# Two matmul jobs merged or re-split, a first tile converted by itself, and a reordered end, in a fp32 streaming encoder kernel on one core

## The chip, the cores and the metric

One Trainium2 chip, one core. The metric is the time of one execution on the device in microseconds (us), as the median of several runs. The trace is of one further execution.

## What is computed

A two-layer encoder step on 512 prompt tokens (one new stream) and 8 sample streams of 16 tokens, model width 2048, all in fp32:

```python
h_n = rmsnorm(h, g_mix);  z = h_n @ w_in            # six parts of 1024 columns: u, gp, q, k, v, gr
pooled = trailing_mean(u, windows 2/4/8/16) - u     # four groups of 256 channels
y_pool = (pooled[group] @ w_pool[group]) * pool_scale * silu(gp)
S_new  = S * chunk_decay + (k * k_decay)^T @ v      # retention, 4 heads, per stream
o      = (scores * D) @ v + (q * q_decay) @ S;  o = groupnorm(o) * g_gn * silu(gr)
h = h + concat(y_pool, o) @ w_out
h = h + sigmoid(rmsnorm(h, g_ple) @ w_pg) * (p @ w_ple)
# after two layers: y = rmsnorm(h, g_final); outputs also the pooling history and all states S
```

## The kernel before

Every large product is written as three fp32r products: each operand is split into a leading part (`hi`, a ScalarE copy that rounds) and a residue (`lo`, a VectorE subtraction), and TensorE adds hi*hi, lo*hi and hi*lo in PSUM. A `mm` on unsplit fp32 tiles stands in the trace as two matmul records, each with two passes; a fp32r one is a single record.

**Streams.** TensorE runs 40 streams (`stream`, L1264), 20 a layer: for each of 4 heads `uq`, `kv` and `gt` (gates), then 4 of `w_out`, then 4 of `w_pg`. A stream goes over 16 k-steps `s` of 128 rows of weights; a step does 5 tiles (`tile`, L1268): four of 128 columns or tokens for the prompt (`t` 0 to 3), one for the 128 sample tokens (`t` 4), three matmuls of 512 columns each, so 15 per step, into five PSUM banks `acc`. Weights come in pairs of steps (`load_pair`, L275, SyncE's queue) into two raw buffers, are split by ScalarE (`hi`, L443) and VectorE (`lo`, L779) into two buffers `Whi`, `Wlo`; a buffer is free when TensorE has finished the pair before the last one (`w_used`). The last two steps of a stream are done tile by tile (L1301 to L1310), so that banks empty one after another; the next stream starts behind it with its first pair already split.

**Jobs.** Small matmuls are put between steps: the function `jobs(s)` is called behind step `s`, on every engine in the same order, and each engine works through its list in program order. They write two PSUM banks `side` in turn; their order is fixed in `side_units` (L66), and VectorE copies each bank out (`evac`, L813). Three kinds matter here.
- `pool_map` (L1382): pooled means times `w_pool`, for the prompt two banks of 2 fp32 `mm` of 512 columns each, behind step 5 of each `kv` stream; the sample's behind step 6.
- `stream_update` (L1463): the state update of one sample stream, two fp32r matmuls of 48 rows (three split parts of 16 tokens stacked along the rows) and 256 columns. Streams 0 to 3 lie at rows 0 to 47 of `X`, streams 4 to 7 at rows 64 to 111. They run in `gt` streams, units 0,1 behind step 8, 2,3 behind 9, 4 behind 12, 5 behind 13, 6,7 behind 14. The stack is made by DMA through DRAM (`write_kv` L577, `stack_kv` L589, ScalarE's queue, behind steps 4 and 6).
- VectorE's pooling sums and rotations (`kv_jobs`, L962), before `pool_map` and between the weight residues.

**Start.** ScalarE converts k-step 0 of the input (sample part, then prompt part), then the first weight pair as a whole (L518 to L521); VectorE likewise (L871 to L874). TensorE starts with the whole pair split. The input, 5.2 MB, comes mostly through GpSimd's queue (`load_x`, L264), followed there by `HS`, `rope` and `cs`. SyncE issues weight pair m when pair m-2 has been split (L292).

**End.** Behind the last stream VectorE and ScalarE do gate, sum and squares of the last 512 columns tile by tile (`gate_ple` L1155, `add_tile` L1229, L741); TensorE sums squares with `ones` (`sums` L1322), transposes half of the output (`turn_back` L1588), and spreads the row of 1/rms over partitions (`rows` L1339, from `diagonals` L841); VectorE scales the other half (L1246), ScalarE the transposed one (L749). SyncE stores all: 8 single transposed tiles of 256 KB, 4 blocks of 512 KB, 2 of the sample (L295 to L306).

## Time and profile before

| | us |
|---|---|
| median of 3 runs (lowest, highest) | 2483.32 (2482.88, 2484.76) |
| profiled execution, its own time | 2485.69 |
| its span in the trace | 2483.9 |
| TensorE matmuls busy | 2458.3 (99%) |
| VectorE busy | 1019.7 (41%) |
| ScalarE busy | 627.8 (25%) |
| GpSimd busy | 201.1 (8%) |

Times in the trace count from the span's start. Matmuls overlap in the records (their ends are modelled, 0.39 us for a matmul of 512 columns), so a cost on TensorE is read from start to start.

### The profile page before, as it was taken

What the parts mean: (1) busy time and instruction counts of PE and PEld (TensorE: products, weight loads), DVE (VectorE), ACT (ScalarE), POOL (GpSimd) and SP (SyncE); (2) the same over time, 40 slices, a digit from 0 to 9 for tenths busy, and PEclk for the clock granted to TensorE, in tenths of its full rate; (3) what the DMA queues carried; (4) which work ended last, traced back from release to release, by engine and by line L of the source; (5) the groups of instructions that cost most, each with busy time, mean ns of one, the idle gap of its engine ahead of it and who ended that gap; (6) DMA issues with size and microseconds to landing.
All of it is one profiled execution on the core that took longest, in us unless ns stands there. A gap on an engine that the chain in (4) does not pass through costs nothing.

```text
span 2483.9 us, 27162 instructions
## 1 busy us (share of the span) xinstructions
PE 2458.3 (99%) x11202; PEld 2006.9 (81%) x11202; DVE 1019.7 (41%) x1565; ACT 627.8 (25%) x987; POOL 201.1 (8%) x301
## 2 busy tenths in 40 slices
PE   8999999999999999999999999999999999999997
PEld 6888888888887888888888788788788788888886
DVE  5343343343345234444543423433434542344444
ACT  5121121121132223322332112112122232232223
POOL 1101001001001000000010110110110100000000
PEclk9999999999999999999999999999999999999998
DMA  6343243243244333223242432432432433322322
GB/s 207 98 126 117 72 120 117 78 119 117 79 120 120 98 98 106 77 78 110 82 150 70 132 108 76 132 106 76 133 107 71 132 121 112 106 71 82 94 70 100
DMA packets 175611, 259.85 MB, mean 105 GB/s; under 512 B 15968, under 2 KB 121760, under 8 KB 174208
## 3 DMA queue, kind: packets, MB, share of 16 engines
q1 hardware_dynamic: 143616, 173.38, 22.9%
q0 software_dynamic: 21456, 71.76, 8.7%
q10 hardware_dynamic: 10416, 12.97, 2.2%
q8 instruction: 88, 1.44, 0.2%
q14 instruction: 35, 0.29, 0.0%
HBM read 221.30 MB, written 36.76 MB: 104 GB/s over the span
## 4 chain that ended last, share of the span: by engine, by line
PE 98%; DMA 1%; DVE 1%; ACT 0%; issue 0%; POOL 0%; DVEq 0%; ACTq 0%; SPq 0%; POOLq 0%
PE acc L1262 87%; PE side L1262 8%; PE osb L1457 1%; DMA raw<-in_w_in 1%; PE side L1319 0%; PE side L1420 0%; PE side L1334 0%; DMA Z<-in_x_t 0%; PE side L1364 0%; DVE HT L1247 0%; PE osb L1262 0%; DVE HT L1232 0%; DVE Z L1164 0%; DVE Wlo L784 0%; DVE stage L869 0%
## 5 line engine op out<-in xcount | busy, mean ns | idle before, releaser
L1262 PE MATMUL acc<-Ahi,Whi 128*128 128x512 f32 x2048 | 815.6, 398 | 10.5 <-DVE Wlo L784 10.1
L1262 PE MATMUL acc<-Alo,Whi 128*128 128x512 f32 x2048 | 799.1, 390 | 0.0
L1262 PE MATMUL acc<-Ahi,Wlo 128*128 128x512 f32 x2048 | 798.7, 390 | 0.0
L449 ACT ACTIVATE Whi<-raw 128x1024 fp32r<-128x1024 f32 x320 | 338.9, 1059 | 1504.7 <-PE acc L1262 1492.2
L784 DVE TENSOR_TENSOR Wlo<-raw,Whi 128x1024 fp32r<-128x1024 f32 x320 | 392.2, 1226 | 776.9 <-ACT Whi L449 776.9
L1262 PEld LDWEIGHTS acc<-Ahi,Whi 128*128 128x128 f32 x2048 | 385.1, 188 | 97.1 <-DVE Wlo L784 10.5
L1262 PE MATMUL acc<-Whi,Ahi 128*128 128x512 f32 x1152 | 455.5, 395 | 0.6 <-ACT stage L516 0.5
L1262 PEld LDWEIGHTS acc<-Alo,Whi 128*128 128x128 f32 x2048 | 385.0, 188 | 82.1
L1262 PE MATMUL acc<-Whi,Alo 128*128 128x512 f32 x1152 | 448.6, 389 | 0.0
L1262 PE MATMUL acc<-Wlo,Ahi 128*128 128x512 f32 x1152 | 448.4, 389 | 0.0
L1262 PEld LDWEIGHTS acc<-Ahi,Wlo 128*128 128x128 f32 x2048 | 385.4, 188 | 77.7 <-issue 1.0
L1262 PEld LDWEIGHTS acc<-Whi,Ahi 128*128 128x128 f32 x1152 | 216.4, 188 | 48.6 <-ACT stage L516 2.8
L1262 PEld LDWEIGHTS acc<-Wlo,Ahi 128*128 128x128 f32 x1152 | 216.5, 188 | 45.7 <-issue 1.9
L1262 PEld LDWEIGHTS acc<-Whi,Alo 128*128 128x128 f32 x1152 | 216.3, 188 | 45.4
L362 POOL DMA_DIRECT2D out_new_ret_sample<-Ss x64 | 47.1, 737 | 770.2 <-DVE Ss L1014 768.3
L818 DVE COPY Z<-side 128x512 f32<-128x512 f32 x40 | 27.7, 692 | 196.2 <-PE side L1262 196.2
L788 DVE SCALAR_TENSOR_TENSOR Alo<-HT,par,Ahi 128x512 fp32r<-128x512 f32 x96 | 70.5, 744 | 5.8 <-ACT Ahi L470 5.8
L470 ACT ACTIVATE Ahi<-HT,par 128x512 fp32r<-128x512 f32 x96 | 66.7, 713 | 13.7 <-issue 13.7
L1014 DVE SCALAR_TENSOR_TENSOR Ss<-Ss,head,side 128x512 f32<-128x512 f32 x64 | 45.4, 741 | 49.7 <-PE side L1262 49.7
L829 DVE TENSOR_TENSOR Ss<-Ss,stage 128x512 f32<-128x512 f32 x71 | 50.9, 717 | 1.4
L491 ACT ACTIVATE stage<-HT 128x512 f32<-128x512 f32 x76 | 45.9, 622 | 8.6 <-DVE Ss L829 8.0
L788 DVE SCALAR_TENSOR_TENSOR Alo<-side,par,Ahi 128x128 fp32r<-128x128 f32 x80 | 22.5, 345 | 62.0 <-ACT Ahi L477 62.0
(177 smaller groups left out, 1376.1 us busy)
## 6 DMA issues: line engine op xcount, KB each, us to landing
raw<-in_w_in SPq DMA_DIRECT2D x384, 256.0 KB, 3.0
raw<-in_w_out SPq DMA_DIRECT2D x128, 256.0 KB, 3.3
raw<-in_w_pg SPq DMA_DIRECT2D x128, 256.0 KB, 3.2
Ss<-in_state_ret POOLq DMA_DIRECT2D x64, 256.0 KB, 5.6
out_new_ret_sample<-Ss POOLq DMA_DIRECT2D x64, 256.0 KB, 2.9
X<-kv_parts ACTq DMA_DIRECT2D x16, 384.0 KB, 5.5
kv_parts<-stage ACTq DMA_DIRECT2D x16, 256.0 KB, 2.3
Z<-in_x_t POOLq DMA_DIRECT2D x4, 1024.0 KB, 5.7
```

Source lines behind the costliest of these rows:

```text
L362: po.dma_start(nst_v[l, STREAMS[b], h], Ss[:, b % 4]).then_inc(s_out[b % 4], 16)
L449: nc.scalar.activation(Whi[:, p % 2], raw[:, p % 2], ACT.Copy).then_inc(w_hi, 1)
L470: nc.scalar.activation(Ahi[:, k, 0:NP], HT[:, k], ACT.Copy, scale=scale).then_inc(a_hi, 1)
L491: nc.scalar.activation(stage[:, k % 2], HT[:, k], ACT.Square).then_inc(sq_done, 1)
L784: nc.vector.tensor_tensor(Wlo[:, p % 2], raw[:, p % 2], Whi[:, p % 2].bitcast(F32), ALU.subtract) \
L788: return nc.vector.scalar_tensor_tensor(out=out, in0=whole, scalar=par[:, col + k:col + k + 1], in1=lead.bitcast(F32), op0=ALU.mult, op1=A ...
L818: return lambda bank: nc.vector.tensor_copy(dst, bank[:, 0:dst.free_size()] if len(dst.shape) == 2 else bank[:, 0:dst.free_size()].rearran ...
L829: nc.vector.tensor_tensor(sqacc, sqacc, stage[:, k % 2], ALU.add).then_inc(sq_added, 1)
L1014: evac(("ds", l, h, b), lambda bank: nc.vector.scalar_tensor_tensor(out=state, in0=state, scalar=head[:, C_GS:C_GS + 1], in1=bank, op0=ALU ...
L1262: return nc.tensor.matmul(out, lhsT, rhs, start=start, stop=stop)
L1457: last = nc.tensor.matmul(osb[rows, 0:DH], qTm[:, half, b * BLOCK:(b + 1) * BLOCK], Ss[:, j, half], start=False, stop=(part == 1 and half ...
```

## The change

Between the two kernels:
- `stream_update` does two streams (s and s+4) at once: one fp32r matmul of 112 rows and 512 columns per half of the state, with keys in a new tile `XK` (in the memory of `stage`) and values in `X` side by side, zeros in the rows that don't belong. 8 matmuls a head in place of 16. The zeros are written once to DRAM (`zeros`) and copied from there: three DMAs a head on GpSimd's queue, one more on ScalarE's, whose stack is now five DMAs in place of two. ScalarE waits for the last update before it writes `stage`.
- `pool_map` of the prompt takes split operands: 6 fp32r matmuls a bank in place of 2 fp32 ones; ScalarE and VectorE split `w_pool` and the pooled means (two instructions each a head). The jobs move: map behind step 7, the sample's behind 8, turned queries behind 9; VectorE's query rotation comes first, behind step 0.
- The first tile: input step 0 (prompt part), then the first weight step alone; TensorE runs 12 matmuls of `ones` ahead of it.
- The last stream: its last four steps tile by tile, with the sums of squares between the tiles; gate, sum and square of each tile follow each other; the row of 1/rms comes from four matmuls on `rstd` itself, with no `diagonals`; the stores are 4 pairs of tiles and 2 of the sample on SyncE, 4 blocks on GpSimd.

The core of the diff:

```diff
-        stage = sb("stage", [P, 2, NW])
+        stage, XK = shared(("stage", [P, 2, NW], F32), ("XK", [P, SB // 2, DH], F32R))
...
+        pool_hi, pool_lo, wpool_hi, wpool_lo = X[:, 0:2], X[:, 2:4], XK[:, 0:2], XK[:, 2:4]
...
+        zeros = nc.dram_tensor("zeros", [STACK_BASE, SB // 2, DH], F32, kind="Internal").ap()
...
+                    sp.dma_start(dst, src).then_inc(w_first if m == 0 and kk == 0 else w_landed[p % 2], 16)
...
-                for k in (KTOK + 2 * i, KTOK + 2 * i + 1):
-                    sp.wait_ge(y_done, k - KTOK + 1)
-                    sp.dma_start(a["y_prompt_t"][:, k - KTOK], HT[:, k]).then_inc(y_out, 16)
-                sp.wait_ge(yt_done, 2 * i + 2)
-                sp.dma_start(a["y_prompt"][i * P:(i + 1) * P, :], y_tok[i // 2][:, i % 2]).then_inc(y_out, 16)
-            ys = a["y_sample"].rearrange("b s n -> (b s) n")
+                k = KTOK + 2 * i
+                sp.wait_ge(y_done, 2 * i + 2)
+                sp.dma_start(a["y_prompt_t"][:, k - KTOK:k - KTOK + 2], HT[:, k:k + 2]).then_inc(y_out, 16)
+                if i == 2:
+                    sp.wait_ge(ys_last, 1)
+                    sp.dma_start(ys[:, D - NW:D], HS[:, D - NW:D]).then_inc(y_out, 16)
             sp.wait_ge(ys_first, 1)
             sp.dma_start(ys[:, 0:D - NW], HS[:, 0:D - NW]).then_inc(y_out, 16)
-            sp.wait_ge(ys_last, 1)
-            sp.dma_start(ys[:, D - NW:D], HS[:, D - NW:D]).then_inc(y_out, 16)
-            sp.wait_ge(y_out, 16 * (KT - KTOK + NPT + 2))
...
+            po.memset(ones[:], 1.0).then_inc(zeroed, 1)
...
+                if l == 0:
+                    po.wait_ge(x_cleared, 1)
+                    settle(po)
+                    po.dma_start(zeros, X[0:STACK_BASE, :, 0:DH].bitcast(F32)).then_inc(zeros_out, 16)
...
+                        po.wait_ge(side_free, freed("ds", l, h, b // 2 * 2 + 1))
                         settle(po)
...
+                    if hh == 0:
+                        po.wait_ge(zeros_out, 16)
+                    po.wait_ge(side_free, freed("map", l, h, 1))
+                    settle(po)
+                    for rows, cols in ((slice(0, STACK_BASE), slice(DH, NW)), (slice(STACK, STACK_BASE), slice(0, DH)),
+                                       (slice(STACK_BASE, STACK_ROWS), slice(0, DH))):
+                        po.dma_start(X[rows, :, cols].bitcast(F32), zeros[0:rows.stop - rows.start]) \
+                            .then_inc(x_zeroed, 16)
                     for b in range(4):
...
+            for i in range(NPT):
+                po.wait_ge(yt_done, 2 * i + 2)
+                settle(po)
+                po.dma_start(a["y_prompt"][i * P:(i + 1) * P, :], y_tok[i // 2][:, i % 2]).then_inc(yt_out, 16)
...
+
+            ac.wait_ge(x_in[0], 32)
+            nc.scalar.activation(Ahi[:, 0, 0:NP], HT[:, 0], ACT.Copy, scale=par[:, PC[0]:PC[0] + 1]).then_inc(a_hi, 1)
+            ac.wait_ge(w_first, 16)
+            ac.wait_ge(w_used, 1)
+            nc.scalar.activation(Whi[:, 0, 0], raw[:, 0, 0], ACT.Copy).then_inc(first_hi, 1)
+            nc.scalar.activation(Ahi[:, 0, NP:TOK], xs[:, 0], ACT.Copy, scale=par[:, PC[0]:PC[0] + 1]) \
+                .then_inc(first_hi, 1)
+            ac.wait_ge(w_landed[0], 16)
+            nc.scalar.activation(Whi[:, 0, 1], raw[:, 0, 1], ACT.Copy).then_inc(w_hi, 1)
...
+                        if s == 1:
+                            ac.wait_ge(head_in, hh * 48 + 48)
+                            if hh:
+                                ac.wait_ge(hs_mix, hh)
+                            nc.scalar.activation(wpool_hi, wpool[:], ACT.Copy).then_inc(wpool_high, 1)
+                        if s == 4:
+                            ac.wait_ge(pooled, hh + 1)
+                            nc.scalar.activation(pool_hi, pooledT[:, :, 0:NP], ACT.Copy).then_inc(pool_high, 1)
...
+                            ac.dma_start(XK[rows].bitcast(F32), parts[:, :, 0:DH]).then_inc(kv_stacked, 16)
+                            ac.dma_start(X[rows, :, i * DH:(i + 1) * DH].bitcast(F32), parts[:, :, DH:NW]) \
+                                .then_inc(kv_stacked, 16)
+                        ac.dma_start(XK[STACK:STACK_BASE].bitcast(F32), zeros[0:STACK_BASE - STACK]) \
+                            .then_inc(kv_stacked, 16)
...
+                    ac.wait_ge(side_ready, ready("ds", l, h, SB - 1))
...
+                        if q == DEPTH * G_LAYER - 1:
+                            ac.wait_ge(h_new, H_NEW * (DEPTH - 1) + 6 + t + 1)
+                            nc.scalar.activation(last_sq[t], HT[:, 12 + t], ACT.Square).then_inc(sq_done, 1)
...
+            ve.wait_ge(a_hi, 1)
+            residue(Alo[:, 0, 0:NP], HT[:, 0], 0, PC[0], Ahi[:, 0, 0:NP])
+            ve.wait_ge(first_hi, 1)
+            nc.vector.tensor_tensor(Wlo[:, 0, 0], raw[:, 0, 0], Whi[:, 0, 0].bitcast(F32), ALU.subtract) \
+                .then_inc(first_lo, 1)
+            ve.wait_ge(first_hi, 2)
+            residue(Alo[:, 0, NP:TOK], xs[:, 0], 0, PC[0], Ahi[:, 0, NP:TOK]).then_inc(a_lo, 1)
+            ve.wait_ge(w_hi, 1)
+            nc.vector.tensor_tensor(Wlo[:, 0, 1], raw[:, 0, 1], Whi[:, 0, 1].bitcast(F32), ALU.subtract) \
+                .then_inc(w_lo, 1)
...
                         if s == 0:
+                            if hh == 0:
+                                ve.wait_ge(zeros_out, 16)
+                            turn_queries(0)
+                            turn_queries(1)
+                            ve.wait_ge(q_rot, hh + 1)
+                        if s == 1:
                             ve.wait_ge(acc_out["V"], count(q - 1, 1))
...
-                        if s == 1:
...
-                        if s == 2:
+                            ve.wait_ge(wpool_high, hh + 1)
+                            nc.vector.tensor_tensor(wpool_lo, wpool[:], wpool_hi.bitcast(F32), ALU.subtract) \
+                                .then_inc(wpool_low, 1)
+                        if s == 3:
...
-                        if s == 3:
...
-                        if s == 4:
-                            turn_queries(0)
                         if s == 5:
-                            turn_queries(1)
+                            ve.wait_ge(pool_high, hh + 1)
+                            nc.vector.tensor_tensor(pool_lo, pooledT[:, :, 0:NP], pool_hi.bitcast(F32), ALU.subtract) \
+                                .then_inc(pool_low, 1)
                             if l:
...
+                        if s == 7:
                             for i in range(2):
                                 evac(("map", l, h, i), copy(HT[:, 2 * h + i]))
-                        if s == 6:
...
-                        if s == 8:
+                        if s == 9:
                             evac(("qs", l, h), copy(qT[:, :, NP:TOK]))
 
...
+                    def update_stream(n):
+
+                        pair, half = divmod(n, 2)
+                        state = Ss[:, pair % 2 * 2:pair % 2 * 2 + 2, half]
+                        evac(("ds", l, h, n), lambda bank: nc.vector.scalar_tensor_tensor(
+                            out=state, in0=state, scalar=head[:, C_GS:C_GS + 1],
+                            in1=bank.rearrange("p (b c) -> p b c", b=2), op0=ALU.mult, op1=ALU.add))
...
+                    if q == DEPTH * G_LAYER - 1:
+                        for t in range(NPT):
+                            if t >= 2:
+                                ve.wait_ge(gated, n * NT + t - 1)
+                            scaled(q, t, stage[:, t % 2])
+                            gated_tile(t)
+                            add_tile(t)
+                        gated_tile(NPT)
+                        return
                     scaled(q, 0, stage[:, 0])
...
+            add_tile(NPT)
...
-            diagonals(2 * DEPTH)
...
+                if k == KTOK + 4:
+                    ve.wait_ge(gfin_in, 32)
+                    ve.wait_ge(rstd_done, 2 * DEPTH + 2)
+                    nc.vector.scalar_tensor_tensor(out=HS[:, D - NW:D], in0=HS[:, D - NW:D], scalar=rstd[:, NPT:NT],
+                                                   in1=gfin_hi[:, D // 2 - NW:D // 2], op0=ALU.mult, op1=ALU.mult) \
+                        .then_inc(ys_last, 1)
...
+            pe.wait_ge(zeroed, 1)
+            for _ in range(12):
+                nc.tensor.matmul(side[:, 0, 0:P], ones[:], ones[:], start=True, stop=True)
...
+                    if q == 0 and s == 0:
+                        if t == 0:
+                            pe.wait_ge(first_lo, 1)
+                        if t == NPT:
+                            pe.wait_ge(a_lo, 1)
...
+                if q == DEPTH * G_LAYER - 1:
+                    for s in range(KT - 4):
+                        if s % 2 == 0:
+                            pe.wait_ge(w_lo, q * PAIRS + (s // 2 + 3))
+                        for t in range(NT):
+                            tile(s, t)
+                        jobs(s)
+                    pe.wait_ge(w_lo, q * PAIRS + PAIRS + 2)
+                    for t in range(NT):
+                        for s in range(KT - 4, KT):
+                            tile(s, t)
+                        if t:
+                            last_sums(t - 1)
+                    return
...
+                    if q == 0 and s == 1:
+                        pe.wait_ge(w_lo, 3)
...
+                for t in range(NPT):
+                    last = nc.tensor.matmul(bank[:, t:t + 1], part[:, t * P:(t + 1) * P], ones[:, 0:1],
+                                            start=(i == 0 and t == 0), stop=(i == NPT), skip_group_check=True)
...
+                                cols = slice(i * P, (i + 1) * P)
+                                mm(bank, wpool_hi[:, c, cols], pool_hi[:, c], c == 0, False)
+                                mm(bank, wpool_lo[:, c, cols], pool_hi[:, c], False, False)
+                                last = mm(bank, wpool_hi[:, c, cols], pool_lo[:, c], False, c == 1)
...
-                        if s == 5:
-                            pe.wait_ge(pooled, hh + 1)
+                        if s == 7:
+                            pe.wait_ge(wpool_low, hh + 1)
+                            pe.wait_ge(pool_low, hh + 1)
                             pool_map(0)
                             pool_map(1)
-                        if s == 6:
+                        if s == 8:
...
-                        if s == 8:
+                        if s == 9:
...
+                    def stream_update(n):
+                        bank = unit("ds", l, h, n)
+                        if n == 0:
+                            pe.wait_ge(x_zeroed, hh * 48 + 48)
+                            pe.wait_ge(kv_stacked, hh * 80 + 80)
+                        pair, half = divmod(n, 2)
+                        s = STREAMS[2 * pair]
+                        mm(bank, XK[0:STACK_ROWS, s, half * P:(half + 1) * P], X[0:STACK_ROWS, s]) \
+                            .then_inc(side_ready, 1)
...
-            for i in range(3):
+            last_sums(NPT)
+            for i in range(4):
                 turn_back(i)
-            sums(2 * DEPTH)
-            for i in range(3, 5):
-                turn_back(i)
-            rows(2 * DEPTH)
-            for i in range(5, 2 * NPT):
+            bank = unit("row", 2 * DEPTH)
+            pe.wait_ge(rstd_done, 2 * DEPTH + 1)
+            for t in range(NPT):
+                last = mm(bank[:, t * P:(t + 1) * P], rstd[:, t:t + 1].to_broadcast([P, P]), ident[:])
+            last.then_inc(side_ready, 1)
+            for i in range(4, 2 * NPT):
```

## Rows read from the trace of the kernel before

**Rows 1.** The page, chain that ended last, share of the span by engine
```profile
PE 98%; DMA 1%; DVE 1%; ACT 0%; issue 0%; POOL 0%; DVEq 0%; ACTq 0%; SPq 0%; POOLq 0%
```
**Rows 2.** TensorE's costliest group by form: busy us, mean ns, then idle us before and releaser
```profile
L1262 PE MATMUL acc<-Ahi,Whi 128*128 128x512 f32 x2048 | 815.6, 398 | 10.5 <-DVE Wlo L784 10.1 <-issue 0.4
```
**Rows 3.** Timeline of TensorE, the map of head 3, layer 0: start us, duration us
```profile
652.65 3.59 PE L1262 MATMUL side<-kT,Sp 128*128 128x512 f32 x8
655.68 0.79 PE L1262 MATMUL acc<-Whi,Ahi 128*128 128x512 f32 x1
656.31 0.40 PE L1262 MATMUL acc<-Wlo,Ahi 128*128 128x512 f32 x1
```
**Rows 4.** Timeline of TensorE, a split side job behind step 11, last stream
```profile
2440.46 0.62 PE L1262 MATMUL side<-X,pT_hi 128*128 128x512 f32 x2
...
2441.82 0.39 PE L1262 MATMUL acc<-Ahi,Whi 128*128 128x512 f32 x1
```
**Rows 5.** Timeline of TensorE, updates behind step 8, head 1, layer 0
```profile
353.56 0.39 PE L1262 MATMUL acc<-Whi,Alo 128*128 128x512 f32 x1
353.87 0.51 PE L1262 MATMUL side<-X 48*128 48x256 f32 x4
354.31 0.50 PE L1262 MATMUL acc<-Ahi,Whi 128*128 128x512 f32 x1
...
357.18 0.39 PE L1262 MATMUL acc<-Whi,Ahi 128*128 128x512 f32 x1
```
**Rows 6.** The same, updates behind steps 13 (one) and 14 (two)
```profile
380.49 0.50 PE L1262 MATMUL side<-X 48*128 48x256 f32 x2
380.92 0.50 PE L1262 MATMUL acc<-Ahi,Whi 128*128 128x512 f32 x1
...
382.51 0.72 PE L1262 MATMUL side<-X 48*128 48x256 f32 x4
383.16 0.50 PE L1262 MATMUL acc<-Ahi,Whi 128*128 128x512 f32 x1
```
**Rows 7.** Timeline of TensorE, matmuls of 120 rows between ones of 128 rows
```profile
645.17 0.39 PE L1262 MATMUL side<-head,vd 120*128 120x128 f32 x2
645.40 0.39 PE L1262 MATMUL side<-head,Z 128*128 128x128 f32 x2
```
**Rows 8.** Timelines of the first 34 us, TensorE, ScalarE, VectorE, TensorE
```profile
9.85 0.80 PE L1262 MATMUL acc<-Ahi,Whi 128*128 128x512 f32 x1 [9.85 <-DVE Wlo L784]
...
15.57 0.50 PE L1262 MATMUL acc<-Wlo,Ahi 128*128 128x512 f32 x1
...
31.21 1.06 ACT L449 ACTIVATE Whi<-raw 128x1024 fp32r<-128x1024 f32 x1 [5.13 <-DMA raw<-in_w_in]
...
32.31 1.23 DVE L784 TENSOR_TENSOR Wlo<-raw,Whi 128x1024 fp32r<-128x1024 f32 x1 [4.93 <-ACT Whi L449]
...
33.59 0.50 PE L1262 MATMUL acc<-Ahi,Whi 128*128 128x512 f32 x1 [0.25 <-DVE Wlo L784]
```
**Rows 9.** Timeline of VectorE in the `kv` stream of head 3, layer 0
```profile
646.04 0.42 DVE L818 COPY kT<-side 128x256 f32<-128x256 f32 x1 [2.49 <-PE side L1262]
646.39 1.22 DVE L784 TENSOR_TENSOR Wlo<-raw,Whi 128x1024 fp32r<-128x1024 f32 x1
647.52 2.35 DVE L953 TENSOR_TENSOR XF<-Z,cs 128x1024 f32<-128x1024 f32 x2
```
**Rows 10.** Timeline of VectorE, the last weight residue of the kernel
```profile
2442.63 1.22 DVE L784 TENSOR_TENSOR Wlo<-raw,Whi 128x1024 fp32r<-128x1024 f32 x1
```
**Rows 11.** Timeline of the end, GpSimd, VectorE, SyncE's queue
```profile
2463.97 1.57 POOL L425 TENSOR_TENSOR rstd<-ms,mhalf 128x4 f32<-128x4 f32 x2 [33.63 <-DVE ms L1236]
...
2467.97 5.36 DVE L1247 SCALAR_TENSOR_TENSOR HT<-HT,par,side 128x512 f32<-128x512 f32 x8 [2.23 <-PE side L1262]
...
2468.75 1.00 SPq L298 DMA_DIRECT2D out_y_prompt_t<-HT  x2
```
**Rows 12.** Stretch of the final stores: busy by engine, TensorE clock, DMA share, GB/s
```profile
2470.00:2483.00 13.00, 0.29 (x3) 0.05 (x1) 3.99 (x7) 2.48 (x3) 0.00 (x0) 0.63 1.01 392
```

More of the change, by code:

```diff
@@ L316, in _ @@
             po.memset(mhalf[:], -0.5).then_inc(zeroed, 1)
-            po.memset(ones[:], 1.0).then_inc(zeroed, 1)
             po.memset(qTm[:], 0.0).then_inc(zeroed, 1)
@@ L739, in _ @@
                     gates(g)
-            for t in range(NPT):
-                ac.wait_ge(h_new, H_NEW * (DEPTH - 1) + 6 + t + 1)
-                nc.scalar.activation(last_sq[t], HT[:, 12 + t], ACT.Square).then_inc(sq_done, 1)
             ac.wait_ge(h_new, H_NEW * DEPTH)
@@ L1328, in sums, with last_sums @@
                 bank = unit("sum", nn)
-                parts = (sqacc, *last_sq) if last_norm else (sqacc,)
-                for i, part in enumerate(parts):
-                    if i:
-                        pe.wait_ge(sq_done, nn * KT + 12 + i)
-                    for t in range(NPT):
-                        last = nc.tensor.matmul(bank[:, t:t + 1], part[:, t * P:(t + 1) * P], ones[:, 0:1],
-                                                start=(i == 0 and t == 0), stop=(i == len(parts) - 1),
-                                                skip_group_check=True)
-                last.then_inc(side_ready, 1)
+                for t in range(NPT):
+                    last = mm(bank[:, t:t + 1], sqacc[:, t * P:(t + 1) * P], ones[:, 0:1])
+                last.then_inc(side_ready, 1)
+            def last_sums(i):
+                nn = 2 * DEPTH
+                if i == 0:
+                    pe.wait_ge(sq_added, nn * KT + 12)
+                else:
+                    pe.wait_ge(sq_done, nn * KT + 12 + i)
+                bank = unit("sum", nn)
+                part = last_sq[i - 1] if i else sqacc
+                for t in range(NPT):
+                    last = nc.tensor.matmul(bank[:, t:t + 1], part[:, t * P:(t + 1) * P], ones[:, 0:1],
+                                            start=(i == 0 and t == 0), stop=(i == NPT), skip_group_check=True)
+                if i == NPT:
+                    last.then_inc(side_ready, 1)
             def rows(nn):
@@ L1461, in stream_outputs @@
                             last.then_inc(os_ready, 1)
-                    def stream_update(b):
-                        bank = unit("ds", l, h, b)
-                        if b == 0:
-                            pe.wait_ge(kv_stacked, hh * 32 + 32)
-                        s = STREAMS[b]
-                        block_rows = slice(s // 4 * STACK_BASE, s // 4 * STACK_BASE + STACK)
-                        kv = X[block_rows, s % 4]
-                        for half in range(2):
-                            last = mm(bank[:, half * DH:(half + 1) * DH], kv[:, half * P:(half + 1) * P], kv[:, DH:NW])
-                        last.then_inc(side_ready, 1)
+                    def stream_update(n):
[7 more added lines that the diff above has]
+                            .then_inc(side_ready, 1)
                     def gate_jobs(s):
```

71 lines of the change are left out of this document (33 added, 38 removed).

## The prediction

> **What bounds the kernel now.** I read the chain of waits first: TensorE holds 98% of it [rows 1]. The groups by form then show what TensorE waits for: 10.1 us on the weight residue, 9.85 of them at the very start [rows 2, 8], and nothing worth a name in the middle. VectorE, ScalarE and DMA are hidden. So in the middle a change is worth what it takes off TensorE's own sequence, from start to start, and costs what it makes TensorE wait. The start and the end are read by themselves. Every price below is against the profiled execution (2485.69 us, span 2483.9), whose time is 2.4 us above the median of 2483.32; the difference is applied to the median. Some 0.2% (5 us) is what a measurement of this kernel can tell from no change.
>
> **The map.** The prompt's two banks take 8 records (4 fp32 `mm`): 656.31 - 652.65 = 3.66 us with one `acc` matmul among them, so 3.43 us alone [rows 3]. The new one is 12 fp32r matmuls of 512 columns. Six such in a side job took 2441.82 - 2440.46 = 1.36 us, 0.227 each, and the `acc` matmul follows without a pause [rows 4]: 2.72 us. Saved 0.71 a head, 8 heads: **5.7 us**.
>
> **The updates.** Behind step 8 two units (4 matmuls of 48 rows) take 354.31 - 353.87 = 0.44 us. The matmul before them is held 0.31 us in place of 0.227 (0.09 more), and the 12 matmuls behind them take 357.18 - 354.31 = 2.87 in place of 2.72 (0.15 more): 0.68 in all [rows 5]. The new pair of units is two matmuls of 512 columns: 0.45, if 112 rows count as a full array. Saved 0.22, and the same behind step 9. One unit alone costs 0.43, two in a row behind step 14 cost 0.65 [rows 6], since only units from different halves of the rows overlap. Behind step 13 one unit with both switches is 0.43 + 0.24 against 0.23: 0.44 saved. Behind step 14 it is 0.65 + 0.24 against 0.45: 0.44. Behind step 12 the unit follows the column-tiled `osb` matmuls, so that the switches stay: 0.20. A head saves 0.22 + 0.22 + 0.20 + 0.44 + 0.44 = 1.53, 8 heads: **12.3 us**. What 112 rows cost no row shows. Below: nothing; nearest row: matmuls of 120 rows next to 128, where two records take 0.23 us against the 0.22 of 128 rows [rows 7]; above: the full switch of the 48-row form, 0.24 at each of 5 places, 9.6 us in all. I take nothing, since 120 rows are nearest. A gain beyond it is excluded by the 512 columns.
>
> The 48-row matmuls can be priced by a rule of the Trainium skill too. "TensorEngine Tiling (Array Packing)", section Key Properties, says that tiles work independently and in parallel, and that a change of tiling mode drains the engine. By the first half alone the old form costs 0.44 a pair and joining it brings nothing, and this part of the sum would be about zero; the rows with their 0.24 us around each group side with the second half.
>
> **What hides the new instructions.** A head adds two ScalarE copies and two VectorE residues (0.7 and 1.2 us), and moves the query rotation (some 3.8 us with its two small operations [rows 9]) ahead of the pooling sums. Behind it in VectorE's queue stand weight residues, for which TensorE waits. The tightest is in head 3, with four doublings: the residue ended at 647.6 and TensorE is through step 5 at 652.65 [rows 3, 9], 5.0 us later. Ahead of it come 3.8 + 0.7 more, but VectorE stood idle 2.5 us there: it ends some 2 us later, 2.9 before the need. Zero. The map then needs both splits behind step 7, two steps (6.8 us) later than before: zero. ScalarE's stack is five DMA issues in place of two, GpSimd's three more; behind the stack two steps pass before the first update, and what queues behind GpSimd's three are state stores that wait for those updates anyway. Store 0 of a pair now waits for the second unit, 0.7 us. Zero.
>
> **The start.** TensorE's first matmul at 9.85 waits for input step 0 and the whole pair [rows 8]. Split, the chain is shorter by half a copy (0.5), half a residue (0.6): some 1.1 us. The 12 matmuls of `ones` may also bring the clock up: the first 14 matmuls stood 0.43 us apart, at 1.2 GHz, until 15.6 [rows 8], 0.2 us more than later, 2.8 us. But none of these 3.9 us reaches the end. At 33.59 TensorE waits for the residue of the fourth pair, which ends at 33.53, after weights that landed at 31.2 behind the input that fills all queues [rows 8]. Loads go out in the same order, held by the same conversions. So I take **0.1 us**: TensorE waits there (and one pair earlier) for what it gained.
>
> By the Trainium skill, "TensorE: Matmul & The Clock Gate", section "Why this matters for your kernels", one warms the clock with matmuls ahead of the work. By it the sum would have 2.8 us more.
>
> **The end.** First a new wait: before tile 0 of the last four steps TensorE needs the last weight pair, until now needed two steps later. Its residue ends at 2443.85 [rows 10], the side job ahead of step 12 ends at 2441.82 [rows 4]: **2.05 us** of standstill, in no shadow. It can't be earlier, as its buffer is held by the steps just before. Then 60 matmuls (13.6), four sums of squares between and behind them (8 fp32 records of 0.11, plus 0.1 to switch, so 3.9) and the last one (0.9); VectorE and ScalarE keep up with a tile every 2.7 us (three operations of 0.7, one of 0.6), so the last square is there. With 0.5 us to GpSimd that is 2443.9 + 18.3 + 0.5 = 2462.7 for the start of 1/rms, against 2463.97: 1.3 us gained. From there to VectorE's scaling took 4.0 us [rows 11]; now 1.05 for the power and 8 fp32 records at 0.11 or, at the lower clock, 0.21 each, with 0.3 of latencies: 2.2 to 3.0, say 2.5. Scaling starts at 2465.2, 2.8 earlier. The first store needs two tiles now (0.7 later) on SyncE, while GpSimd can issue its first block at about 2465; from 2468.75 to about 2466.3. From then on DMA is the bound: the final stores moved 392 GB/s at a DMA share of 1.01 over 13 us [rows 12], and the bytes are the same 5.24 MB, 13.4 us. Fewer issues bring nothing, issue was ahead of the engines. So the end comes **2.3 us** earlier, the standstill counted; bounds: 0 (GpSimd's stores start slowly) and 4.5 (no standstill, higher clock).
>
> **Sum.** 5.7 + 12.3 + 0.1 + 2.3 = 20.4: 2483.3 - 20.4 = **2463 us**, 0.8% faster.
>
> **The rivals.**
> - The start pays: the fourth pair lands earlier since TensorE asks sooner. For it: 3.9 us are won before. Against: its issue waits for conversions that wait for input. 2459.5. Chance 0.07.
> - The clock falls back: the standstill ahead of the third and fourth pair, up to 3 us, leaves TensorE idle as it never is before in the streams, and after its idle start the slower pace cost 2.8 us [rows 8]. Lost behind the last standstill that hides nothing, some 2 us of that: 2465. Chance 0.08.
> - 112 rows switch the array: 9.6 lost, 2472.5. Against: [rows 7]. Chance 0.07.
> - The end brings nothing or costs 2, with the standstill at full price and stores from two queues in each other's way: 2465.5 to 2467.5. Chance 0.13.
> - Independent tiles, the skill's rule: updates bring nothing, 2475. Against: [rows 5]. Chance 0.02.
> - Slower: VectorE is late in every `kv` stream, and TensorE waits before step 6 for the residue that stands behind rotation, doublings and the residue of `w_pool`. It decides once that residue is 2.9 us later than worked out; each further us costs 8. To lose the 20.4 and 5 more, it must be 6.1 us late in all heads, the two light ones too: 2488.5. Chance 0.02.
>
> **The numbers.** The forecast has 0.61, own range 2461 to 2465. The start, clock and end rivals bring the range to 2459 to 2468; outside are the 112-row and tile cases and the slower one, with some tails. Faster by over 0.2% 0.96, within 0.02, slower 0.02.
>
> **What would show it.** Right: map 12 records at 0.227; updates of 112 rows with 0.227 before and behind; TensorE starts near 8.7, and at step 6 of the first stream still waits until 33.5; a wait of 2 us for VectorE ahead of step 12 in the last stream; final stores at some 390 GB/s starting 2.3 us sooner against the end of the stream. Wrong: TensorE idle in `kv` streams, or step 6 of the first stream started before 33.

## The result, and the profile after

The changed kernel takes 2474.2 us (median of 6 runs, 2472.8 to 2476.2), the one before 2484.04 (6 runs, 2482.5 to 2485.2): a ratio of 0.996, 95% interval 0.995 to 0.9971. It is faster, by 9.8 us; the forecast was 20.4 us, and 2474.2 lies outside its range. The profiled execution took 2476.16 us, its span is 2474.3. Its page, the totals, the chain by engine and TensorE's first group ([rows 1, 2] before):

```profile
PE 2449.8 (99%) x11200; PEld 2014.2 (81%) x11200; DVE 1034.5 (42%) x1581; ACT 641.1 (26%) x1005; POOL 218.7 (9%) x330
...
PE 97%; DVE 1%; DMA 1%; issue 0%; ACT 0%; DVEq 0%; ACTq 0%; POOL 0%; SPq 0%
...
L1341 PE MATMUL acc<-Ahi,Whi 128*128 128x512 f32 x2048 | 812.5, 397 | 7.6 <-DVE Wlo L922 3.6
```

TensorE is still the bound. Since it is, its timeline cut at the first `acc` matmul of each of the 40 streams says where the time went. Differences of the two profiled executions, after less before:

| stretch | us | predicted |
|---|---|---|
| start and first stream (it ends at 69.54, now 70.10) | +0.56 | -0.1 |
| 8 `kv` streams, 0.61 to 0.63 each | -4.9 | -5.7 |
| 8 gate streams, 0.76, 0.65, 0.77, 0.54 and 0.76, 0.75, 0.75, 0.54 | -5.5 | -12.3 |
| 6 query streams of heads 1 to 3, 0.21 to 0.34 each | +1.5 | 0 |
| first stream of layer 1 (58.52, now 57.74) | -0.8 | 0 |
| the other streams but the last | -0.1 | 0 |
| last stream and end (2394.22 to 2483.86, now 2385.02 to 2474.34) | -0.3 | -2.3 |

They sum to -9.5, by which the spans differ (2483.86 and 2474.34).

**Map** (TensorE's timeline, head 3, layer 0; [rows 3] before): 12 matmuls take 659.51 - 656.71 = 2.80 us, 0.233 each.

```profile
656.71 2.96 PE L1341 MATMUL side<-X,XK 128*128 128x512 f32 x12
659.51 0.40 PE L1341 MATMUL acc<-Whi,Ahi 128*128 128x512 f32 x1
```

**Updates** (the same view, head 1 of layer 0; [rows 5, 6] before). Behind step 8 two units take 0.48 us and some 0.03 around them. Behind step 13 one unit (at 378.71) takes 0.34; behind step 14 the second unit comes 0.62 us after the first, and waits for VectorE:

```profile
352.56 0.64 PE L1341 MATMUL side<-X,XK 112*128 112x512 f32 x2
353.04 0.40 PE L1341 MATMUL acc<-Ahi,Whi 128*128 128x512 f32 x1
...
378.71 0.50 PE L1341 MATMUL side<-X,XK 112*128 112x512 f32 x1
379.05 0.40 PE L1341 MATMUL acc<-Ahi,Whi 128*128 128x512 f32 x1
...
380.44 0.40 PE L1341 MATMUL side<-X,XK 112*128 112x512 f32 x1
381.06 0.50 PE L1341 MATMUL side<-X,XK 112*128 112x512 f32 x1 [0.22 <-DVE Ss L1081]
381.39 0.40 PE L1341 MATMUL acc<-Ahi,Whi 128*128 128x512 f32 x1
```

VectorE's timeline of the same stretch shows no idle time from the last chunk's output (377.90) to the emptying of the gate banks (386.01). The bank that TensorE waits for at 381.06 is emptied from 380.28 to 381.00, behind the sample output's three operations:

```profile
377.90 0.43 DVE L1057 BATCH_NORM_STATS2 st<-side 128x6 f32<-128x256 f32 x1 [3.97 <-PE side L1341]
...
379.53 0.43 DVE L1057 BATCH_NORM_STATS2 st<-osb 128x6 f32<-128x256 f32 x1
379.87 0.41 DVE L1058 COPY HS<-osb 128x256 f32<-128x256 f32 x1
380.20 0.17 DVE L1063 BATCH_NORM_AGGREGATE mv<-st 128x2 f32<-128x6 f32 x1
380.28 0.72 DVE L1081 SCALAR_TENSOR_TENSOR Ss<-Ss,head,side 128x512 f32<-128x512 f32 x1
...
384.53 1.56 DVE L1097 TENSOR_SCALAR HT<-HT,mv,gr 128x256 f32<-128x256 f32 x4
386.01 2.46 DVE L917 TENSOR_TENSOR Z<-acc,rstd_row 128x512 f32<-128x512 f32 x4
```

TensorE's first matmul of the next stream, and then the same two rows in the kernel before:

```profile
386.86 0.45 PE L1341 MATMUL acc<-Ahi,Whi 128*128 128x512 f32 x1
```
```profile
387.69 2.46 DVE L869 TENSOR_TENSOR Z<-acc,rstd_row 128x512 f32<-128x512 f32 x4
...
388.74 0.39 PE L1262 MATMUL acc<-Ahi,Whi 128*128 128x512 f32 x1
```

The first of the four emptyings ends 0.67 us after its start, so the first bank is free at 386.69 and the next stream begins at 386.86; in the kernel before they were 388.36 and 388.74. The 0.38 us of room has shrunk to 0.17, and the sample's bank, which ScalarE empties only after four activations that follow VectorE, is late: TensorE starts on it at 389.78, 0.32 after the matmul before.

**Last stream.** TensorE, then the granted clock by stretch. Columns of the second: stretch, its length, busy us of TensorE, its weight loads, VectorE, ScalarE and GpSimd, clock, DMA share, GB/s.

```profile
2432.39 0.39 PE L1341 MATMUL side<-X,pT_lo 128*128 128x512 f32 x1
2434.70 0.61 PE L1341 MATMUL acc<-Ahi,Whi 128*128 128x512 f32 x1 [1.91 <-DVE Wlo L832]
2435.10 0.63 PE L1341 MATMUL acc<-Ahi,Wlo 128*128 128x512 f32 x1
```
```profile
2432.60:2434.70 2.10, 0.19 (x2) 0.01 (x1) 1.82 (x2) 2.10 (x4) 0.00 (x0) 1.00 0.00 0
2434.70:2438.20 3.50, 3.50 (x9) 2.75 (x10) 0.00 (x0) 0.94 (x2) 0.00 (x0) 0.53 0.00 0
2438.20:2452.90 14.70, 14.70 (x78) 12.47 (x77) 8.21 (x12) 4.97 (x8) 0.00 (x0) 0.99 0.00 1
```

The standstill is the predicted one: 2.30 us from start to start (2432.39 to 2434.70), 2.07 more than a matmul. What was not in the sum comes behind it: nine matmuls are some 0.43 us apart (1.2 GHz) in place of 0.227 (2.4 GHz).

**End** ([rows 11, 12] before), timeline of VectorE, GpSimd, SyncE's queue, then the stretch of the stores:

```profile
2454.76 0.16 DVE L1310 TENSOR_SCALAR ms<-side 128x4 f32<-128x4 f32 x1 [0.21 <-PE side L1442]
...
2455.11 1.32 POOL L443 TENSOR_TENSOR rstd<-ms,mhalf 128x4 f32<-128x4 f32 x1 [33.96 <-DVE ms L1310]
...
2457.74 3.38 DVE L1321 SCALAR_TENSOR_TENSOR HT<-HT,par,side 128x512 f32<-128x512 f32 x5 [0.88 <-PE side L1341]
...
2459.17 1.66 SPq L306 DMA_DIRECT2D out_y_prompt_t<-HT  x2
```
```profile
2461.00:2473.00 12.00, 0.00 (x0) 0.00 (x0) 2.75 (x5) 1.66 (x2) 0.69 (x2) 0.55 1.02 399
```

From the first store to the end are 15.17 us (2474.34 - 2459.17), before 15.11 (2483.86 - 2468.75). From the side job ahead of step 12 to the first store are 26.55 us (2459.17 - 2432.62), before 26.93.

### The profile page after: what moved, and what is told of

Same layout as the page of the kernel before. It is cut to its first block, busy times and chain, and to the rows that moved or that the text cites. A ratio compares the mean times of both kernels' runs of the same rounds, so it can differ in the third digit from the quotient of the medians.

```text
span 2474.3 us, 27280 instructions
## 1 busy us (share of the span) xinstructions
PE 2449.8 (99%) x11200; PEld 2014.2 (81%) x11200; DVE 1034.5 (42%) x1581; ACT 641.1 (26%) x1005; POOL 218.7 (9%) x330
## 4 chain that ended last, share of the span: by engine, by line
PE 97%; DVE 1%; DMA 1%; issue 0%; ACT 0%; DVEq 0%; ACTq 0%; POOL 0%; SPq 0%
PE acc L1341 87%; PE side L1341 8%; PE osb L1569 1%; DMA raw<-in_w_in 1%; DMA Z<-in_x_t 0%; PE side L1419 0%; PE side L1532 0%; PE side L1472 0%; DVE st L1057 0%; DVE Sp L1073 0%; DVE Ss L1081 0%; PE side L1442 0%; DVE HT L1321 0%; DVE Wlo L832 0%; PE osb L1341 0%
## 5 line engine op out<-in xcount | busy, mean ns | idle before, releaser
L1341 PE MATMUL side<-X,XK 128*128 128x512 f32 (+1 forms) x160 | 49.2, 413 | 1.0 <-DVE Ss L1081 0.2
L367 POOL DMA_DIRECT2D Ss<-in_state_ret x64 | 46.4, 727 | 22.1 <-DMA out_new_ret_sample<-Ss 19.5
```

The lines of the kernel that those rows point to most:

```text
L367: po.dma_start(Ss[:, b % 4], st_v[l, STREAMS[b], h]).then_inc(s_in[b % 4], 16)
L1341: return nc.tensor.matmul(out, lhsT, rhs, start=start, stop=stop)
```

## The experiments

Three readings were to be told apart for the gate streams: **V**, VectorE's queue up to the bank emptying is the bound; **B**, only the side bank behind step 14; **S**, 112 rows switch the array. For the last stream there was **C**: the standstill and the slower clock behind it make up the loss. For the first there was **D**: the landing of weights and input sets its end. In the table "streams" is TensorE's time from the end of the first stream to the end of the last (2382.79 us in the changed kernel), which leaves out how fast the input lands; "clock fell" is whether the matmuls behind the last standstill stood 0.43 apart in the profiled execution (in the changed kernel's they did). Ratios are to the kernel before on the same chip, with 95% intervals; without one there was one run.

| | median us | ratio | streams, less the changed kernel's | clock fell |
|---|---|---|---|---|
| norm late | 2470.95 | 0.9948 (0.9935 to 0.996) | -5.2 | no |
| side bank first | 2475.01 | 0.9963 (0.9951 to 0.9976) | +0.3 | yes |
| both moves | 2467.13 | 0.9935 (0.9921 to 0.9948) | -8.7 | no |
| last pair later | 2471.48 | 0.995 (0.9937 to 0.9962) | -3.9 | no standstill |
| moves and pair | 2463.91 | 0.9917 (0.9903 to 0.993) | -10.8 | no standstill |
| standstill filled | 2474.01 | 0.9957 (0.9943 to 0.9971) | -1.6 | no |
| old start | 2475.13 | 0.996 (0.9947 to 0.9972) | 0.0 | yes |
| 128 rows | 2464.59 | | -9.7 | no |
| first store single | 2463.81 | 0.9918 (0.9904 to 0.9931) | -10.8 | no standstill |
| old map | 2479.45 | | +4.9 | yes |
| adds between | 2474.44 | | -0.7 | no |
| before, norm late | 2481.76 | | -1.9 to the kernel before | no standstill |

**Norm late**

```diff
-                        if s == 15:
-                            finish_norm()
...
                     for t in range(NPT):
                         scaled(q + 1, t, Z[:, t])
+                    finish_norm()
...
+                    ve.wait_ge(o_norm, hh + 1)
                     nc.vector.tensor_tensor(both, ...
```


> The changed kernel with one thing moved on VectorE: the five normalisations of the retention output (2.2 us a head) come behind the four emptyings of the gate banks, not ahead of them. Theory V (VectorE's queue, back to back from the output of the last chunk to the emptying of the first gate bank, sets when the next stream may start): the banks come free 2.0 us earlier, the first steps of the three query streams of each layer lose their 0.21 to 0.34 us waits, the stall behind step 14 (0.39 us more than the plain distance) stays: 1.2 to 1.6 us less than the changed kernel in all, 2472.7. Rival S (the array switches for 112 rows and the wait behind step 14 is part of that): no stream changes, 2474.2.

The six query streams lost 0.31 to 0.35 us each, as V says and S does not: 2.0. The amount was too low, because head 3 has the same lateness in two more places: its gate stream became 0.59 us shorter and the stream behind it 0.37, 1.9 in both layers. Another 1.6 us of the 5.2 is the clock, which stayed up behind the last standstill here.

**Side bank first**

```diff
                             update(3)
+                            update_stream(5)
                             ve.wait_ge(os_ready, hh + 1)
...
-                        for b in {12: (4,), 13: (5,), 14: (6, 7)}.get(s, ()):
+                        for b in {12: (4,), 14: (6, 7)}.get(s, ()):
```


> The changed kernel, with VectorE adding update unit 5 right behind the decayed state of the last chunk, ahead of the sample output's statistics, copy and aggregation. Theory V: the 0.62 us between the two update matmuls behind step 14 falls to 0.23, but VectorE's own queue up to the first emptying is as long as before, so the next stream waits 0.3 to 0.4 us more at its first bank: the whole time stays within 0.5 us of the changed kernel, 2474. Rival B (the loss is that side bank alone): 0.39 us a head come through to the end, 3.1 us in all, 2471. Rival S (array switching for 112 rows): the 0.62 us stay.

TensorE, the same head and step, and the first bank of the next stream:

```profile
382.81 0.64 PE L1342 MATMUL side<-X,XK 112*128 112x512 f32 x2
383.29 0.40 PE L1342 MATMUL acc<-Ahi,Whi 128*128 128x512 f32 x1
...
388.52 0.39 PE L1342 MATMUL acc<-Whi,Alo 128*128 128x512 f32 x1
389.19 0.47 PE L1342 MATMUL acc<-Ahi,Whi 128*128 128x512 f32 x1 [0.28 <-DVE Z L917]
```

The two units are back to back (0.48), and TensorE stands 0.67 us between 388.52 and 389.19 in place of 0.227: what it won at one place it waits at the other. B falls. The medians, 2475.01 and 2474.2, are closer than the times of either kernel scatter. The profiled execution is the longest of its five, 2478.76 us: its first stream ended at 72.2, as it stood longer ahead of step 6 (until 34.57) and then the granted clock was 0.50 for a while, so that steps 6 and 7 took 8.58 us (34.57 to 43.15) in place of 6.93 (33.81 to 40.74).

**Both moves**

> Both moves together in the changed kernel. Theory V: now the side bank is free and VectorE's queue is short too, so 0.39 us behind step 14 and 0.2 to 0.3 us at the next stream's start are both won: 0.6 us a head, 4.4 to 5 us in all, 2469.5, more than the sum of the two moves made alone (1.4 and 0). Rival B: 3.1 in all, the same as the side bank alone. Rival S: nothing, 2474.2.

Gate streams are 0.35 to 0.48 us shorter (0.97 at head 3), query streams 0.31 to 0.35: 8.7 in all, 7.1 without the clock; norm late alone gave 3.6 without the clock, side bank first -0.3. Two edits worth 3.6 and nothing are worth 7.1 together: neither a bank nor a queue alone was the bound. V stands; its amount was again short of head 3's part.

**128 rows**, on the kernel with both moves. The updates here are values by values over 128 rows, so the new states are other numbers.

```diff
-                        mm(bank, XK[0:STACK_ROWS, s, half * P:(half + 1) * P], X[0:STACK_ROWS, s]) \
+                        mm(bank, X[:, s, half * P:(half + 1) * P], X[:, s]) \
```


> Both moves on VectorE, and the update matmuls take values by values over all 128 rows of the value tile in place of keys by values over 112 (the states come out as other numbers). It prices 112 rows. If the height of the array that is used costs at each change between 112 and 128 rows: a pair of updates falls from 0.51 us (0.24 each, and 0.03 behind) to 0.454, 0.055 us a pair and less behind a single one, 0.15 to 0.3 us a head, 1.2 to 2.4 us in all. If it is the way of any new bank or source: no change.

```profile
349.71 0.61 PE L1342 MATMUL side<-X 128*128 128x512 f32 x2
350.17 0.39 PE L1342 MATMUL acc<-Ahi,Whi 128*128 128x512 f32 x1
```

A pair takes 0.454 and nothing around it; each gate stream is 0.11 to 0.17 us shorter than with both moves, 1.1 in all, just under the expected 1.2. So the rival's 9.6 us are excluded. But that the 1.1 are the price of 112 rows is not shown, since the edit also takes the keys' tile `XK` out of the matmul. The map's matmuls read `X` and `XK` too, over all 128 rows, and stand 0.233 apart in the same run. Rows and tile were not varied one by one.

**Before, norm late**: the first edit made in the kernel before.

> The kernel before with the normalisations behind the emptyings, the same move that brought the changed kernel 3.9 us in its streams. Theory V (in the kernel before VectorE was just ahead of TensorE at the end of the gate streams of heads 0 to 2, and became late only by what TensorE gained): little for heads 0 to 2, some 0.1 us each at the next stream, and at head 3, where VectorE was late in the kernel before too, 0.38 and 0.38 a layer: 1.5 to 2.3 us in all. Rival (the move would help any kernel the same): 3.9 us.

Four query streams lose 0.11 to 0.13, head 3's gate stream and the one behind it 0.38 each: 1.9. The same edit brings 3.6 to the changed kernel, so about half of that lateness is what the change itself made.

**Last pair later**

```diff
-                    pe.wait_ge(w_lo, q * PAIRS + PAIRS + 2)
+                    pe.wait_ge(w_lo, q * PAIRS + PAIRS + 1)
+                    for t in range(2):
+                        for s in range(KT - 4, KT - 2):
+                            tile(s, t)
+                    pe.wait_ge(w_lo, q * PAIRS + PAIRS + 2)
                     for t in range(NT):
-                        for s in range(KT - 4, KT):
+                        for s in range(KT - 2 if t < 2 else KT - 4, KT):
                             tile(s, t)
```


> The changed kernel, and in the last stream steps 12 and 13 of tiles 0 and 1 go ahead of everything that needs the last pair of weights. Theory C (2.07 us of standstill and then 9 matmuls at the half clock, 0.2 us each): neither is left, the last matmul of the stream ends 3.6 to 3.9 us earlier, and the stores and the end with it: 2470.4. Rival (the end is set by the stores or by VectorE's and ScalarE's work on the tiles, which now follow each other more closely in the first two): the stream ends earlier, the end of the kernel by less than 2 us.

The stream took 64.06 us in place of 67.87: 3.8, the standstill and the clock, as C says. In the trace it goes through to the end: from the last `acc` matmul to the end of the span are 21.6 us, 21.4 in the changed kernel. The median fell by 2.7 only, and missed the expected 2470.4 by 1.1. That fits a clock that had not fallen in every timed execution of the changed kernel, but the timed ones show no clock behind the standstill, so this is not shown.

**Standstill filled**: 8 matmuls into a bank that nobody reads are put ahead of the wait.

```diff
+                    for _ in range(8):
+                        mm(osb[:], Whi[:, 0, 0, 0:P], Ahi[:, 0, 0:NP])
                     pe.wait_ge(w_lo, q * PAIRS + PAIRS + 2)
```


> The changed kernel with 8 matmuls of 512 columns, which compute nothing that is used, in the standstill of the last stream (1.8 of its 2.07 us). Theory C (the standstill brings the clock down to one half for the 9 matmuls behind it, 1.8 us): the clock stays at 1.00, the wait is as long as before, and the stream is 1.6 to 1.8 us shorter, 66.2 in place of 67.87. Rival (the clock falls for another reason, as it stayed up behind the same standstill in two other runs): the 9 matmuls stay 0.43 us apart.

The wait and the nine slow matmuls' stretch, this kernel first, then the kernel with both moves, whose standstill is as long as the changed kernel's (2.30 from start to start) and is not filled:

```profile
2431.95:2434.03 2.08, 1.98 (x9) 1.31 (x7) 1.82 (x2) 2.08 (x4) 0.00 (x0) 1.00 0.00 0
2434.03:2437.53 3.50, 3.50 (x15) 2.92 (x16) 0.34 (x1) 0.95 (x2) 0.00 (x0) 1.00 0.00 0
```
```profile
2424.30:2426.40 2.10, 0.18 (x2) 0.01 (x1) 1.82 (x2) 2.10 (x4) 0.00 (x0) 1.00 0.00 0
2426.40:2429.90 3.50, 3.50 (x15) 2.91 (x16) 0.36 (x1) 0.93 (x2) 0.00 (x0) 1.00 0.00 0
```

Filled, the stream is 1.59 us shorter at the same wait. But the rival's half sentence holds too: unfilled, the clock fell in four profiled executions of eight with this standstill (the changed kernel, side bank first, old start, old map) and stayed in four (norm late, both moves, 128 rows, adds between). The four streams in which it stayed are as short as the filled one, within 0.02 us. So the clock is worth 1.6 us here; that filling keeps it up, one filled execution does not show, and the timed medians, 2474.2 and 2474.0, do not tell the two apart.

**Moves and pair**

> Both moves on VectorE and the later need of the last pair, together. If the causes are independent: 2467.1 less the standstill of 2.07 us (the clock did not fall in the profiled run with both moves, so there is less left to win than the 3.8 us of the run with the later pair alone): the last matmul of the last stream ends at 2440.9 in the trace, 2465.0 in time. If the tiles' work on VectorE and ScalarE becomes the bound at the end: no less than 2467.

The last `acc` matmul ended at 2440.7, the time is 1.1 us under the expectation. The parts add: 7.1 + 3.8 = 10.9, measured 10.8 in the streams. At 0.8% under the kernel before this is about where the forecast for the change had been, and it beats both kernels.

**First store single**, on top of that: the first two tiles are stored one by one.

> The kernel with both moves and the later pair, and its first store of two prompt tiles issued as two stores of one tile. Theory (from the first store on DMA is the bound, 1.0 of its share at some 400 GB/s, so the end follows the first store): the first store is issued 0.6 us earlier, the end comes 0.3 to 0.6 us earlier, 2463.5. Rival (GpSimd's stores or the smaller packets of the first two set it): the same time, 2463.9.

The first store was issued 5.6 us behind the last `acc` matmul in place of 6.3, and the span ended 20.8 behind it in place of 21.6, DMA at 394 GB/s between. The medians differ by 0.1 us, where 0.3 to 0.6 were expected and the times scatter by 3: the profile shows it, the times do not.

**Old start**: the first pair whole, input step 0 whole, no matmuls of `ones`.

> The changed kernel with the start of the kernel before: input step 0 whole, the first pair of weights whole, no matmuls of ones. Theory D (the start is set by the landing of the input and of the fourth pair): the first matmul starts 0.5 us later, the first stream ends within 0.5 us of the changed kernel's, apart from how fast the input lands in that run; time 2474.2 give or take 0.7. Rival (the new start pays): 1 to 3.9 us more, 2475.2 to 2478. Rival (the new start costs, as the first stream ended 0.56 us later than before): 2473.5.

The first stream ended at 68.95. Eleven profiled executions with the new start ended it between 68.1 and 72.2, median 69.0; three with the old one at 68.95, 69.27 and 69.54. So D holds in the main: the new start changes less than the landing of the input scatters. It does not show a gain of nothing. The median, 2475.13, lies 0.2 above the expected band and just below the rival's, with intervals that overlap; and in the two executions in which TensorE had no wait ahead of step 6 (128 rows, first store single) the first stream ended earliest, at 68.1.

**Old map** (fp32 products again, the splits left in place) and **adds between** (the first layer's last additions back between the scalings of the gate tiles):

```diff
-                                mm(bank, wpool_hi[:, c, cols], pool_hi[:, c], c == 0, False)
-                                mm(bank, wpool_lo[:, c, cols], pool_hi[:, c], False, False)
-                                last = mm(bank, wpool_hi[:, c, cols], pool_lo[:, c], False, c == 1)
+                                last = mm(bank, wpool[:, c, cols], pooledT[:, c, 0:NP], c == 0, c == 1)
```
```diff
                         scaled(q, t + 2, stage[:, t])
+                        if g == G_OUT - 1:
+                            add_tile(t)
                     for t in (2, 3, 4):
                         gated_tile(t)
+                        if g == G_OUT - 1:
+                            add_tile(t)
...
-                if l + 1 < DEPTH:
-                    for t in range(NT):
-                        add_tile(t)
```


> The changed kernel, with the prompt's map back to two fp32 products a bank (the splits stay on ScalarE and VectorE and are not used). By the trace each of the eight kv streams loses what it gained: 0.6 us longer, 59.9, all other streams as they were; 4.9 us in all. If the splits' place on VectorE cost TensorE something hidden in that 0.6, the streams come out longer than the 59.9 of before.

> The changed kernel, with the first layer's last additions back between the scalings of the gate tiles. Theory (the 0.78 us that the first stream of layer 1 gained, which the prediction had not in it, come from the banks that VectorE empties sooner when the additions come last): this stream takes 58.5 again in place of 57.74. Rival (it came from something else, as the turned samples or the residues): 57.74.

With the old map each `kv` stream took 59.9 again, others as they were: the map is worth 0.61 a head and its splits hide. With the additions between, the first stream of layer 1 took 58.55 (the -0.7 of the table is this 0.8 less 1.6 of the clock, which stayed up). The row is ScalarE's in the kernel before, at that stream's fifth bank, held by VectorE's gate product that stood behind four additions:

```profile
1236.14 0.69 ACT L516 ACTIVATE stage<-acc,rstd 128x512 f32<-128x512 f32 x1 [0.57 <-DVE Z L1164]
```

## Why the prediction was wrong

**The map** was right in mechanism; 0.71 a head was 0.61. The 12 matmuls stand 0.233 apart, not 0.227 as the side job of [rows 4], from which the price was taken.

**The updates** are the step that failed, 12.3 us against 5.5 (0.69 a head in the mean), and it failed in three places. Per head, of 1.53:
- 0.74 was won: 0.17 behind step 8, 0.17 behind 9, 0.20 behind 12, 0.20 behind 13. Behind step 14 nothing was won, and head 3 lost 0.20 there.
- 0.24 of the 0.44 behind step 13 did not come. The sum had the array's switch ahead of that unit, and 0.23 us for the new unit. But the distance ahead of it is 0.36 us in both kernels (380.13 to 380.49, now 378.35 to 378.71), and 0.36 in the run with 128 rows too, so it is no switch for 48 rows. VectorE's row of the kernel before names the wait: the copy that empties the side bank ends at 380.44, and the unit starts at 380.49 [rows 6]. Behind that wait the new unit takes 0.34, not 0.23.

```profile
380.03 0.41 DVE L993 COPY HT<-side 128x256 f32<-128x256 f32 x1
```

- 0.38 behind step 14 is on TensorE to be had, and VectorE did not let it: gate streams shorten by that much once it works off the bank and the queue in another order (both moves, not one).
- 0.13 is what the new matmuls take beyond ones of 128 rows on `X` alone, 1.1 us in all. The prediction said "I take nothing". Whether the rows or the tile `XK` cost it stays open.

**What hides the new instructions: zero** looked for a wait in the wrong stream. It went through the `kv` stream, where VectorE was said to have 2.9 us left, and no wait for it appeared. At the end of the gate stream nothing was added on VectorE; TensorE got there sooner, and VectorE, hidden by the prediction's account and busy for 41% of the span, had no idle time for 8 us and 0.38 us of room, 0.17 after the change. That took the 0.38 above and 1.5 us in the query streams: with both moves these come back. The 0.8 us of layer 1's first stream came the other way, from an edit that the prediction priced only in the last stream.

**The start** held in the main, for the reason given (weights that land behind the input): TensorE waited ahead of step 6 until 33.81, predicted 33.5. Its sign of being wrong, step 6 begun before 33, does not tell much, as the old start's run began it at 32.69 too.

**The end**: the standstill was 2.07, predicted 2.05. "The clock falls back" was a rival, placed at the first stream. There it came true in one of the eleven profiled executions with the new start (side bank first). In the changed kernel's it came true at the standstill that the prediction itself had put in the last stream, for 1.6 us. The rest of the 2.0 that are missing is in the main the first store, 1.43 us behind VectorE's first scaling in place of 1.1. There the sum had not followed its own terms: scaling 2.8 earlier and two tiles for the first store, 0.7, give 2466.65, not 2466.3. That the time from the first store on stays as it was held within 0.1 us, and with the first store 0.7 us sooner the end came 0.8 sooner, so DMA is the bound there. (Two rivals' times are off by 0.3 to 0.4 against the sum as well: the start paying gives 2459.1, the end bringing nothing 2465.2.)

Of the rivals, independent tiles (2475) came nearest to the measured time by luck, as its cause was wrong: a pair of units behind steps 8 and 9 is 0.17 us cheaper joined. By the Trainium skill, "TensorEngine Tiling (Array Packing)", section Key Properties, a change of tiling mode drains the engine; the trace agrees with that half, by 0.24 us around the old group behind step 8 [rows 5].

## What to carry to other kernels

A price taken off the bounding engine is worth only what the next engine has in hand at that place. Before summing such savings, follow the in-order queue of each engine that hands back buffers behind the saving, from its last idle time to the buffer that the bound needs next; its share of the whole span says nothing there. And where an edit makes a waiting place in a dense stream, price the wait and the slower matmuls that may follow it, or give the stream useful work until the data is there, as "last pair later" did.

## What the runs showed of the hardware

- A standstill of 2.07 us in a stream that had been at 2.4 GHz for 2.4 ms was followed by nine matmuls at 1.2 GHz in the changed kernel's profiled execution, and by a slower stretch of the same cost (1.6 us) in three of the seven others with this standstill; in four the clock stayed up. What decides it the runs do not settle.
- The warm matmuls ahead of the start were lost in the changed kernel's trace. They ran from 1.0 to 5.7 us, at 0.11 us a record once the clock had come up, and TensorE then waited until 9.31; the clock was granted and taken back before the first real matmul (columns as in the windows of the last stream):

```profile
4.00:8.00 4.00, 1.67 (x12) 1.48 (x11) 0.09 (x1) 0.84 (x2) 0.64 (x1) 1.00 0.84 291
8.00:9.30 1.30, 0.00 (x0) 0.00 (x0) 1.30 (x3) 1.30 (x4) 1.30 (x3) 0.52 0.35 38
9.30:14.90 5.60, 5.58 (x13) 4.42 (x14) 3.55 (x7) 3.57 (x7) 5.60 (x10) 0.50 0.92 298
14.90:20.00 5.10, 5.10 (x23) 4.16 (x23) 2.40 (x5) 1.13 (x3) 1.19 (x3) 1.00 1.00 358
```

  The slower pace then lasted until 14.97 us; over the eleven executions with the new start until 11.9 to 13.1 in six and 14.8 to 15.3 in five, with the old start, in three, until 13.8, 15.6 and 15.9. The Trainium skill, "TensorE: Matmul & The Clock Gate", section "Why this matters for your kernels", has matmuls run first to warm up where one is to be measured at full clock. In this trace that did not reach the real work, which came 3.6 us behind the warm-up.
- fp32r matmuls of 112 rows and 512 columns on `X` and `XK` stand 0.241 us apart, and the three behind them 0.236, 0.233 and 0.231 (behind step 8, head 1 of layer 0); ones of 128 rows on the same tiles 0.233 in the mean (the map), on `X` alone 0.227 (128 rows).
